# A setup in another order, with the tables' POOL work begun in it

## What was changed

- SP's transfers in the setup come in another order. The lambda and dt loads (before on ACT) come right behind the identity, then `ccols` and `gpre`, the pattern, the eight b loads (before on ACT), `gb` and `bg`, then the positions, now in eight chunks of 512 for 64 partitions, and at the end the four x tiles.
- POOL also loads the memory rows and their gain (before on SP), ahead of the memory weights. ACT issues only the eight c loads.
- DVE, ACT and PE take the state space parameters first, then the rope angles (eight chunks of 512), then the memory branch. The scratch tiles of the angles are tiles of their own now, and the squares' unused output goes to `memn`.
- At the end of the setup POOL waits until DVE has passed the point named `tables` (after the parameters) and makes table 0 there.
- In stage A, POOL issues two conversions ahead of each of the tables 1 to 7, and the last two behind them.

```diff
 def setup_sp(sp, H, T, S):
     sp.dma_start(out=T["ident_f"][:], in_=H["cident"]).then_inc(S["ld_const"], 16)
+    for d in range(2):
+        for ri, src in enumerate((H["lam_re"], H["lam_im"])):
+            for hlf in range(2):
+                sp.dma_start(out=T["lt"][:, d, ri, hlf * 64:(hlf + 1) * 64], in_=src[d]).then_inc(S["ld_lam"], 16)
...
     sp.dma_start(out=T["gpre"][:], in_=col_view(H["pre_norm"]), allow_slow_non_contiguous=True).then_inc(S["ld_const"], 16)
+    sp.dma_start(out=T["patf"][:], in_=H["cpat"]).then_inc(S["ld_pat"], 16)
+    for d in range(2):
+        for hlf in range(2):
+            hs = slice(hlf * 64, hlf * 64 + 64)
+            for ri in range(2):
+                sp.dma_start(out=T["bpar"][hs, ri, d], in_=(H["b_re"], H["b_im"])[ri][d].rearrange("g n q -> n g q")).then_inc(S["ld_b"], 16)
...
-    for rc in range(4):
+    for rc in range(8):
         if rc > 0:
             sp.wait_ge(S["pos_taken"], rc)
-        sp.dma_start(out=T["pos_i"][:], in_=H["pos"][:, rc * 1024:(rc + 1) * 1024].partition_broadcast(128)).then_inc(S["ld_pos"], 16)
...
+        sp.dma_start(out=T["pos_i"][64:128], in_=H["pos"][:, rc * 512:(rc + 1) * 512].partition_broadcast(64)).then_inc(S["ld_pos"], 16)
     for ti in range(4):
         sp.dma_start(out=T["xts"][ti][:], in_=token_rows(H["x"], ti)).then_inc(S["ld_x%d" % ti], 16)
...

 def setup_pool(pool, H, T, S):
     pool.dma_start(out=T["ident_b"][:], in_=H["cident"]).then_inc(S["ld_identb"], 16)
+    pool.dma_start(out=T["memt"], in_=H["mem"].rearrange("(t p) d -> p t d", p=128)).then_inc(S["ld_mem"], 16)
+    pool.dma_start(out=T["gmem"][:], in_=H["mem_norm"].partition_broadcast(128)).then_inc(S["ld_mem"], 16)
...

 def setup_pe(pe, T, S, dv):
...
     pe.wait_ge(S["ld_wkv"], 16)
+    pe.wait_ge(done, dv.at["cre"])
...

 def a_pool(pool, H, T, S):
...
-    for mi, c0 in enumerate(Z_COLS):
-        pool.dma_start(out=H["wsc"][mi], in_=w[:, :, c0:c0 + 128]).then_inc(S["st_wz"], 16)
-    a_tables(pool, H, T, S)
+    for idx in range(1, 8):
+        for i in range(2):
+            mi = 2 * idx - 2 + i
+            pool.dma_start(out=H["wsc"][mi], in_=w[:, :, Z_COLS[mi]:Z_COLS[mi] + 128]).then_inc(S["st_wz"], 16)
+        a_table(pool, H, T, S, idx)
+    for mi in (14, 15):
+        pool.dma_start(out=H["wsc"][mi], in_=w[:, :, Z_COLS[mi]:Z_COLS[mi] + 128]).then_inc(S["st_wz"], 16)
+    for i in range(2):
+        pool.wait_ge(S["st_o%d" % i], 64)
     pool.wait_ge(S["st_wz"], 16 * 16)

 def build():
...
                         setup_pe(pe, T, S, dv)
+                        pool.wait_ge(S["dve_setup"], dv.at["tables"])
+                        a_table(pool, H, T, S, 0)
                         nc.all_engine_barrier()
```

More of the change, by code:

```diff
@@ L167, in setup_dve @@
     c.on(dve.memset(T["vmem"][:, :, :, 128:129], 1.0))
[L168 to L203, removed]
@@ L326, in setup_dve @@
             c.on(dve.tensor_copy(out=dst[lo, d], in_=PS[1 + 2 * d + ri][lo, :]))
-            c.on(dve.tensor_scalar(out=dst[hi, d], in0=PS[1 + 2 * d + ri][hi, :], scalar1=-1.0, scalar2=None, op0=ALU.mult))
+            c.on(dve.tensor_scalar(out=dst[hi, d], in0=PS[1 + 2 * d + ri][hi, :], scalar1=-1.0, scalar2=None, op0=ALU.mult), "cre")
     after()
@@ L343, in setup_act @@
     setup_params_act(act, H, T, S)
[L344 to L350, removed]
-        act.activation(out=T["junk"][:, t], in_=T["memt"][:, t, :], func=AF.Square, accum_out=T["msq"][:, t:t + 1]).then_inc(S["mem_sq"], 1)
-    act.wait_ge(done, dv.at["mem_var"])
-    act.activation(out=T["mrs"][:], in_=T["mrs"][:], func=AF.Sqrt).then_inc(S["mem_std"], 1)
     act.wait_ge(S["ld_dt"], 16)
@@ L361, in setup_act @@
     act.activation(out=T["cs_"][:], in_=T["tC"][:], func=AF.Sin).then_inc(S["ssm_act"], 1)
+    r = slice(64, 128)
+    for rc in range(8):
+        rs = slice(rc * 512, (rc + 1) * 512)
+        act.wait_ge(done, dv.at["arg", rc])
+        act.activation(out=T["rope"][r, rs], in_=T["rope"][r, rs], func=AF.Sin, scale=T["ccols"][r, 1:2]).then_inc(S["rope"], 1)
+    act.wait_ge(S["ld_mem"], 32)
+    for t in range(2):
+        act.activation(out=T["junk"][:, t, :], in_=T["memt"][:, t, :], func=AF.Square, accum_out=T["msq"][:, t:t + 1]).then_inc(S["mem_sq"], 1)
+    act.wait_ge(done, dv.at["mem_var"])
+    act.activation(out=T["mrs"][:], in_=T["mrs"][:], func=AF.Sqrt).then_inc(S["mem_std"], 1)
 def setup_pe(pe, T, S, dv):
@@ L366, in setup_pe @@
     PS, PSB, wkv, memnT = T["PS"], T["PSB"], T["wkv"], T["memnT"]
+    pe.wait_ge(S["ld_lam"], 128)
+    pe.wait_ge(S["ld_const"], 48)
+    n = 0
+    for d in range(2):
+        for ri in range(2):
+            if n:
+                pe.wait_ge(done, dv.at["lam", n])
+            n += 1
+            pe.matmul(PS[0][:, 0:32], lhsT=T["lt"][:, d, ri, :], rhs=T["ident_f"][0:32, 0:32], start=True, stop=True).then_inc(S["lam_tr"], 1)
+    pe.wait_ge(S["ld_c"], 128)
+    for d in range(2):
+        for ri in range(2):
+            for ct in range(4):
+                i = pe.matmul(PS[1 + 2 * d + ri][:, ct * 128:(ct + 1) * 128], lhsT=T["ctl"][:, ct, d, ri, :], rhs=T["ident_f"][:], start=True, stop=True)
+            i.then_inc(S["c_tr"], 1)
     pe.wait_ge(S["ld_identb"], 16)
@@ L465, in a_tables @@
-    for i in range(2):
-        pool.wait_ge(S["st_o%d" % i], 64)
+    d, ct = divmod(idx, 4)
+    gs = slice(ct * 8, ct * 8 + 8)
+    cs = slice(ct * 128, ct * 128 + 128)
+    for part in range(2):
+        n = 2 * idx + part
+        lo = d if part else 1 - d
+        p1 = T["P1"][:, d, lo:lo + NJ, gs].rearrange("p i g -> p g i").unsqueeze(3).to_broadcast(sh)
+        p2 = T["P2"][:, d, lo:lo + NJ, gs].rearrange("p i g -> p g i").unsqueeze(3).to_broadcast(sh)
+        if part == 0:
+            c1, c2 = T["bbre"][:, d, gs, :], T["bbim"][:, d, gs, :]
+            o = T["ATB"][:, d * NG + ct * 8:d * NG + ct * 8 + 8]
+        else:
+            c1, c2 = (T[k][:, d, cs].rearrange("p (g q) -> p g q", g=8) for k in ("creD", "cimD"))
+            o = ym[:, 2, (idx % 2) * 2048:(idx % 2) * 2048 + 2048].rearrange("p (g i q) -> p g i q", g=8, i=NJ)
+        if n > 0:
+            pool.wait_ge(S["a_tab"], n)
+        pool.tensor_tensor(out=tw1, in0=p1, in1=c1.unsqueeze(2).to_broadcast(sh), op=ALU.mult)
+        pool.tensor_tensor(out=tw2, in0=p2, in1=c2.unsqueeze(2).to_broadcast(sh), op=ALU.mult).then_inc(S["a_tw"], 1)
+        pool.wait_ge(S["a_tw"], n + 1)
+        if part == 1 and idx >= 2:
+            pool.wait_ge(S["st_o%d" % (idx % 2)], 16 * (idx // 2))
+        pool.tensor_tensor(out=o, in0=tw1, in1=tw2, op=ALU.add).then_inc(S["a_tab"], 1)
@@ L469, in a_sp @@
+    pool.wait_ge(S["a_tab"], 2 * idx + 2)
+    pool.dma_start(out=H["osc"][ct][:, d].rearrange("p g k -> p (g k)"), in_=ym[:, 2, (idx % 2) * 2048:(idx % 2) * 2048 + 2048]).then_inc(S["st_o%d" % (idx % 2)], 16)
 def a_sp(sp, H, T, S):
```

119 lines of the change are left out of this document (52 added, 67 removed).

## The computation

```python
h = rms(x, pre_norm)
u_ssm, z_ssm, c_q, c_kv, k_rope, z_mla, q_mem, z_mem, gates = split(h @ w_in)
# state space branch, both directions: a = exp(lam_re*dt) * (cos, sin)(lam_im*dt), dt = exp(log_dt)
#   z = (a - 1) / lam,  bb = z * b,  s_t = a * s_(t-1) + bb @ u_t,  y += re(c @ s)
y_ssm = gelu(y + d_skip * u);  y_ssm *= sigmoid(y_ssm @ glu_w + glu_b)
# latent attention, 8 heads, rotary part from cos/sin(positions * inv_freq)
q = rms(c_q) @ w_q_up;  k, v = split(rms(c_kv) @ w_kv_up)
y_mla = softmax(q k^T) v
# memory branch: 256 memory rows, 4 heads
k_mem, v_mem = split(rms(mem) @ mem_w_kv);  y_mem = softmax(q_mem k_mem^T) v_mem
merged = sum(sigmoid(gates[b]) * ((silu(z_b) * y_b) @ w_branch_b) for the three branches)
out = x + rms(merged @ w_out, post_norm)
```

## Baseline

| | |
|---|---|
| runs, median | 2477.83 us |
| profiled execution, its own time | 2471.76 us |
| its span (slowest core, core 4) | 2470.2 us |
| span of the fastest core | 2444.8 us |
| PE busy | 2030.4 us (82%) |
| ACT busy | 1515.0 us (61%) |
| DVE busy | 1046.4 us (42%) |
| POOL busy | 616.3 us (25%) |

### One profiled run, no edit

How to read it: one execution, slowest core, us unless ns; L and a number is a source line. 1 busy time by engine, 2 the same in 40 slices (tenths; PEclk the granted TensorE clock), 3 DMA queues, 4 the chain that set the end, 5 groups by cost and what they waited for, 6 DMA issues and landing times. The chain is left out here.

```text
span 2470.2 us, 49295 instructions; the slowest of 8 cores (2444.8 to 2470.2 us)
## 1 busy us (share of the span) xinstructions
PE 2030.4 (82%) x17408; PEld 1105.5 (45%) x17408; DVE 1046.4 (42%) x1636; ACT 1515.0 (61%) x1853; POOL 616.3 (25%) x410
## 2 busy tenths in 40 slices
PE   0208771299999999999999999695899999999997
PEld 0104330155555555555555555474344444444443
DVE  4366761233343333333433333384545544544532
ACT  0225540099999999999999999585333433433321
POOL 1020899500000000000000000593133333333332
PEclk9959995599999999999999999897899999999998
DMA  9249530333344447344434433614664564465443
GB/s 178 24 48 211 155 137 26 66 76 74 65 94 77 91 91 146 83 98 93 101 81 108 93 81 66 202 40 123 202 154 129 121 155 130 115 162 132 116 96 68
DMA packets 312172, 266.01 MB, mean 108 GB/s; under 512 B 207952, under 2 KB 239440, under 8 KB 307152
## 3 DMA queue, kind: packets, MB, share of 16 engines
q1 hardware_dynamic: 220608, 195.48, 29.3%
q0 software_dynamic: 64528, 59.15, 15.9%
q10 hardware_dynamic: 26800, 8.23, 1.6%
HBM read 229.17 MB, written 95.40 MB: 131 GB/s over the span
## 5 line engine op out<-in xcount | busy, mean ns | idle before, releaser
L939 ACT ACTIVATE PTp<-psa 128x1024 bf16<-128x1024 f32 x1024 | 1015.0, 1022 | 53.5 <-PE psa L882 6.1
L882 PE MATMUL psa<-QT,KT 96*128 96x512 bf16 x2048 | 611.1, 379 | 36.3 <-ACT PTp L939 24.0
L893 PEld LDWEIGHTS psa<-VA,PTp 128*128 128x128 bf16 x8192 | 385.3, 97 | 246.2 <-issue 2.0
L893 PE MATMUL psa<-VA,PTp 128*128 128x65 bf16 x8192 | 416.1, 193 | 0.6 <-ACT PTp L939 0.6
L1535 PE MATMUL psa<-c_hT,wg 128*128 128x512 bf16 x1536 | 366.2, 382 | 3.6 <-DMA wg<-wsc 3.4
L1362 ACT ACTIVATE gth<-psa,bgh 128x512 f32<-128x512 f32 x192 | 131.9, 687 | 295.9 <-PE psa L1535 295.9
L859 PE MATMUL psa<-zh,wzz 128*128 128x512 bf16 x1024 | 305.6, 380 | 2.0 <-issue 2.0
L988 DVE CAST zo<-psa 128x512 bf16<-128x512 f32 x128 | 88.5, 691 | 423.1 <-PE psa L859 423.1
L882 PEld LDWEIGHTS psa<-QT,KT 96*128 96x128 bf16 x2048 | 161.5, 97 | 206.4 <-issue 98.0
L1535 PEld LDWEIGHTS psa<-c_hT,wg 128*128 128x128 bf16 x1536 | 149.8, 98 | 184.6 <-issue 10.0
L1550 PE MATMUL psa<-zT,wbr 128*128 128x512 bf16 x768 | 195.8, 379 | 4.0 <-DVE zT L1397 2.5
(11 more groups left out here) (217 smaller groups left out, 2315.7 us busy)
## 6 DMA issues: line engine op xcount, KB each, us to landing
wg<-wsc SPq DMA_DIRECT2D x192, 256.0 KB, 2.7
wzz<-wsc SPq DMA_DIRECT2D x64, 512.0 KB, 4.4
xt<-x SPq DMA_DIRECT2D x32, 512.0 KB, 8.3
zsc<-zo SPq DMA_DIRECT2D x64, 256.0 KB, 2.8
out<-x POOLq DMA_DIRECT2D x32, 512.0 KB, 4.1
out<-ot POOLq DMA_DIRECT2D x32, 512.0 KB, 6.3
zT<-zsc SPq DMA_DIRECT2D x24, 512.0 KB, 6.7
wsc<-w_in POOLq DMA_DIRECT2D x40, 256.0 KB, 5.1
```

Of the source, the lines that this page charges most:

```text
L882: o = pe.matmul(PS[2 * (n % 2) + i][:, :], lhsT=T["KT"][h % 2][0:96, kt * 128:(kt + 1) * 128], rhs=T["QT"][qi % 2][0:96, :], start=True, s ...
L893: o = pe.matmul(PS[4 + qi % 2][:, q * 65:(q + 1) * 65], lhsT=T["PTp"][n % 3][:, i * 512 + q * 128:i * 512 + (q + 1) * 128], rhs=T["VA"][h ...
L939: act.activation(out=T["PTp"][n % 3][:], in_=T["PSP"][n % 2][:, :], func=AF.Exp, scale=scale).then_inc(S["m_p"], 1)
```

## On the chip

Faster: a run takes 2.7% less time than it did.

The changed kernel takes **2410.18 us** in the median (2408.19 to 2412.49), the kernel before, run beside it, 2478.35: a ratio of **0.9727, 95% interval 0.9712 to 0.9742**, 68.2 us less. The forecast was 2409. The profiled execution is one of 2408.19 us, its span 2406.7 on core 5 (before: 2471.76, core 4), so from profile to profile 63.6 us went. The eight cores span 2383.8 to 2406.7. Some executions, of whichever kernel, run at a lower granted clock on one die and take some per cent longer; the medians and ratios here leave those out.

What follows compares the result with a forecast made beforehand. POOL, held 68.5 us at conversions, was taken to end stage A 86.6 us late. Stage A 79.5 us shorter, less setup 10.3 longer, saves 69 off the 2477.8 median: 2409 us, forecast 2398 to 2425 (0.60), wider range 2383 to 2437.

Steps and rivals of the forecast that it cites:

- the hold: Stage A, POOL: the 68.5 us wait at the last of sixteen conversions should go once they stand between tables.
- The term for the sums: Stage A, DVE: three more sums of the rotated halves meet a table, 3 x 1.96 = 5.9 us.
- The upper end of 237: Stage A: its length in us if POOL's hand is used up twice over; the estimate was 225.7.
- the last pair's landing: End of POOL's stage A: the last two conversions land in about 10 us, part of POOL's 213.5.
- the first: Setup: b loads ahead of the chain; ACT ready near 31, b wanted at 64, landing at 67 us.
- The term of POOL and DVE taking turns: Setup, angles beside table 0: 24 us lost if all eight DVE operations wait, 13 if only the two-input ones.
- stage M would gain nothing in clock: Start of stage M: PE again at half clock, gain taken as 0; up to 10 us if at full clock.
- No meeting (1): Setup: POOL and DVE don't meet, or only on two operations; 11 to 24 us better, 2385 to 2398; chance 0.16.
- Late b (2): Setup: b loads land at 83 or worse, to 95; 16 to 28 us lost, 2425 to 2437; chance 0.10.
- POOL ending stage A (3): Stage A: conversions hold POOL again, 10 us per pair; three or four holds give 2427 to 2437; chance 0.08.
- holds at each pair (4): Stage A: all eight pairs hold POOL, slower than before from 10 us a pair; 2517 at 15; chance 0.04.
- Rival 5: Setup and stage A: table 0 in the setup brings nothing, within the forecast; chance of no change 0.02.

Runs made afterwards that it cites:

- run 1: The kernel before with only stage A's order on POOL changed, two conversions ahead of each of eight tables: 2409.97 us, ratio 0.9748.
- run 6: The changed kernel with POOL's table 0 held until DVE's last angle chunk is done: 2400.09 us, ratio 0.9696.
- Run 5: The changed kernel with gpre counted on the semaphore of the late constants, so the lambda chain doesn't wait for it: 2406.47 us, ratio 0.9719.
- run 7: The changed kernel with angles first, gpre last, table 0 in stage A, and POOL issuing wq, wkv2 and half the conversions in the setup: 2374.56 us, ratio 0.9588.
- run 4: The changed kernel with table 0 back in stage A, two conversions ahead of each of eight tables: 2398.59 us, ratio 0.9701.
- run 9: run 8's kernel with table 0 begun in the setup when the parameters are done, beside the memory branch: 2366.46 us, ratio 0.9567.
- run 8: run 7's kernel with the loads of wq and wkv2 and all conversions put back into stage A: 2364.22 us, ratio 0.9548.
- run 11: The changed kernel with the second rotated half kept in PSUM, so DVE's sum has one input in SBUF: 2398.65 us, ratio 0.9692.

## Afterwards

### Why the prediction came out as it did

**Stage A: the mechanism was the one named.** That the hold would go, that the loop would end the stage and POOL would have slack, is what the trace shows; 226.9 us were forecast with the last wait, 228.2 measured. The term for the sums (three more at 1.96 us, 5.9 in all) is 21.1 - 15.2 = 5.9 on the profiled cores. But it is not a constant, as the prediction treated it: the eight sums took 11.9 to 21.1 us over the cores of the change and 38.1 and 40.5 on two cores of run 1, so that the loop of one and the same code took 213 to 244 us. That the term met its value on the slowest core is luck: not three more sums met a table there but one more (six of eight, with 0.68 in the others), and they took 3.29 us in the mean, not 2.64. The upper end of 237 was reached by run 6's slowest core (236.6) and passed in run 1. POOL needed 209.8 us against 213.5; the last pair's landing, 10, was 6.7.

**Setup: +12.4 us against +10.3, by errors that cancel.** The step that failed is the first. The prediction had the chain ready at ACT's 31 and wanting b at 64, b landing at 67, and so b as the bound. In the trace ACT was ready at 27.6 and the chain's first matmul waited until 32.25 for gpre, which "should have landed by then"; b was wanted at 70.1 and had landed at 65.1, so b's landing itself was well placed (64.4 to 66.4 over the cores); the wait that bound the chain, for gpre, was put at nothing. Run 5 shows that it is gpre's: without that wait b binds, as the prediction had it. The parameters ended at 92.8 instead of 89.7.

The term of POOL and DVE taking turns was 24 and measured 22.1 (27.0 - 4.88). The prediction chose it over 13, which would have been the loss if only the two-input operations waited; the casts and tensor_scalar waited like them. That is the rule of the Trainium skill (SBUF — State Buffer, Who interferes with whom) that the prediction set beside the rows; by it the loss is 24, and the trace agrees with 22.1. An undisturbed chunk took 4.88 (4.97 forecast). Angles and turns together were 2.0 us under the forecast, the memory branch 1.3 over (21.5). Sum: +3.1 - 2.0 + 1.3 = +2.4, and 176.1 where 173.7 stood.

**The rest.** From M's start to the end 2002.4 us against 2000.1, on another core than before. That stage M would gain nothing in clock was right: 0.50 for its first 32 us again.

**Sum.** From profile to profile the gain was 63.6 us where 69.2 stood: setup -2.1, stage A -1.3, the rest -2.3. That the time came out within 1.2 us of the forecast is in part luck: the profiled run before lay 6.6 us under its median, the one after 2.0.

**The rivals.** No meeting (1) fell with the casts at 3.9 us. Late b (2) fell; run 7 shows what would have brought it about: POOL's early loads put b at 98. POOL ending stage A (3) and holds at each pair (4) fell: no issue between tables waited. Rival 5 was half true: table 0 in the setup brings nothing that the time can tell, by the medians of runs 4 and 9 it costs 12 and 2 us.

### What to carry to other kernels

A long idle stretch behind an engine that waits on "issue" is read from what is queued ahead of that issue: put compute between the issues, a pair at a time, and the hold goes without one transfer less. Work moved beside another engine is paid where the two wait for each other (a cast 3.9 us instead of 0.42), so look at the operand kinds of what it will meet, and move an input to PSUM or the work to a place where the other engine is idle. When loads are reordered, list every load on the semaphore that the chain waits for and place each one's landing, the 4 KB constant as well as the large ones.

### What the runs showed of the hardware that was not expected

**A load of 1024 four-byte elements can be the one that a chain waits for.** gpre (4 KB) was issued at 9.1 and landed 23.0 us later, while POOL's queue moved packets of 1.9 KB in the mean. Packets from 20 to 28 us in the change, by queue (packets, MB, share of 16 engines; q0 POOL, q10 ACT, q1 SP):

```profile
q0 software_dynamic: 597, 1.13, 88.9%
q10 hardware_dynamic: 598, 0.15, 14.1%
q1 hardware_dynamic: 598, 0.00, 10.1%
```

Each queue moved as many packets as the others, whatever their size, as in the earlier trace rows. The Trainium skill (DMA: Bandwidth & Descriptors, Queues, rings and completion order) says that each DMA engine goes round its queues packet by packet; the three equal counts agree. In run 8 the same load, issued when less was under way, took 7.6 us.

**Loop and tables fall in step.** On core 6 of run 1 the stores of u came at 220.39, 248.27, 275.99, 304.69, 333.11 and 360.87, 28.1 us apart in the mean, and the stores of the tables 28.1 us apart too. Seven of the eight sums then met the same POOL operation, the second of a table (L466), ended 0.55 us after it and took 3.67 to 8.33 us; the eighth came after the last table. Two chunks of core 6, the sum and then the POOL operation:

```profile
259.63 5.52 DVE L605 TENSOR_TENSOR rope<-rope 32x512 bf16<-32x512 f32 x1
...
260.50 4.09 POOL L466 TENSOR_TENSOR ymlaT<-P,ymlaT 128x2048 f32<-128x2048 f32 x1
...
287.76 5.53 DVE L605 TENSOR_TENSOR rope<-rope 32x512 bf16<-32x512 f32 x1
...
288.63 4.10 POOL L466 TENSOR_TENSOR ymlaT<-P,ymlaT 128x2048 f32<-128x2048 f32 x1
```

On core 5, with the same code, chunks took 21.9 to 29.5 us and the sum 1.84 in the mean. Run 7 shows it more sharply: on core 5 tables and chunks both come 27.3 us apart, and the sums from the second to the seventh take 4.4 to 4.9 us each. So the loops of one run differ by up to 30 us between cores (213.2 and 243.7 in run 1) for no reason in their code, and the time is that of the slowest. With one input in PSUM the sum waits on no core (run 11). The Trainium skill (SBUF — State Buffer, Who interferes with whom) says that a VectorE instruction with at most one input in SBUF, outside the two-port modes, does not contend with GpSimd; the 0.68 us on each of eight cores, with tables running, agrees.
